# Router logits formed tile by tile, and router and experts in one block

**Trace summary.** How to read it: one execution, slowest core, us unless ns; L and a number is a source line. 1 busy time by engine, 2 the same in 40 slices (tenths; PEclk the granted TensorE clock), 3 DMA queues, 4 the chain that set the end, 5 groups by cost and what they waited for, 6 DMA issues and landing times. The chain is left out here.

```text
span 1735.1 us, 19494 instructions
## 1 busy us (share of the span) xinstructions
PE 1493.7 (86%) x7653; PEld 1233.3 (71%) x7653; DVE 983.2 (57%) x1329; ACT 770.5 (44%) x1138; POOL 114.0 (7%) x154
## 2 busy tenths in 40 slices
PE   5789689889899888499999599998998893999994
PEld 4567566677687656399998477786877482999983
DVE  3156446574545534589986522464245435798974
ACT  3222345364424424277775233332143422677761
POOL 1000011200000000112111000000000000011211
PEclk8899789988999999699999799999999996999997
DMA  6523031032251044489996522222311044699985
GB/s 184 89 75 100 2 100 46 4 98 73 83 216 57 25 150 155 150 307 374 371 364 235 175 98 94 76 73 103 131 63 59 4 180 154 231 369 377 362 320 199
DMA packets 109822, 274.44 MB, mean 158 GB/s; under 512 B 40722, under 2 KB 43171, under 8 KB 105123
## 3 DMA queue, kind: packets, MB, share of 16 engines
q1 hardware_dynamic: 73762, 201.60, 32.8%
q10 hardware_dynamic: 26464, 54.79, 9.1%
q0 software_dynamic: 9504, 16.80, 2.6%
HBM read 265.75 MB, written 25.17 MB: 168 GB/s over the span
## 5 line engine op out<-in xcount | busy, mean ns | idle before, releaser
L185 DVE TENSOR_TENSOR w_lo<-w_stage,w_hi 128x2048 fp32r<-128x2048 f32 (+2 forms) x42 | 89.7, 2148 | 244.2 <-ACT w_hi L175 227.1
L175 ACT ACTIVATE w_hi<-w_stage 128x2048 fp32r<-128x2048 f32 (+2 forms) x46 | 82.5, 1807 | 297.6 <-PE bank L239 201.2
L2716 ACT ACTIVATE w_lo<-e_room 128x1536 fp32r<-128x1536 f32 x60 | 89.3, 1489 | 84.0 <-DMA e_room<-in_moe_w_in 81.5
L2720 DVE TENSOR_TENSOR e_wi_lo<-e_room,w_hi 128x1536 fp32r<-128x1536 f32 x60 | 102.9, 1750 | 28.2 <-ACT w_hi L2716 28.2
L2720 DVE TENSOR_TENSOR e_wi_lo<-e_room,w_lo 128x1536 fp32r<-128x1536 f32 x60 | 105.3, 1755 | 18.0 <-ACT w_lo L2716 17.8
L199 DVE TENSOR_TENSOR w_lo<-w_stage,w_hi 128x2048 fp32r<-128x2048 f32 x32 | 73.3, 2289 | 64.4 <-ACT w_hi L193 37.2
L2716 ACT ACTIVATE w_hi<-e_room 128x1536 fp32r<-128x1536 f32 x60 | 86.9, 1499 | 33.0 <-PE bank L239 18.4
L193 ACT ACTIVATE w_hi<-w_stage 128x2048 fp32r<-128x2048 f32 x28 | 53.5, 1913 | 93.1 <-PE bank L239 62.2
L2835 PE MATMUL bank<-e_wi_lo,e_hx_hi 128*128 128x384 f32 x256 | 87.6, 342 | 0.0
L2834 PE MATMUL bank<-e_wi_lo,e_hx_hi 128*128 128x384 f32 x256 | 87.3, 341 | 0.0
L239 PE MATMUL bank<-w_hi,h_sg_hi 128*128 128x512 f32 x192 | 78.3, 408 | 8.9 <-PEq L2155 5.2
(11 more groups left out here) (521 smaller groups left out, 4070.3 us busy)
## 6 DMA issues: line engine op xcount, KB each, us to landing
e_room<-in_moe_w_in SPq DMA_DIRECT2D x128, 768.0 KB, 6.4
e_wo<-in_moe_w_out ACTq DMA_DIRECT2D x16, 1536.0 KB, 10.4
e_room<-in_moe_w_out ACTq DMA_DIRECT2D x14, 1536.0 KB, 10.6
w_stage<-in_x_wkv SPq DMA_DIRECT2D x16, 1024.0 KB, 5.2
w_stage<-in_sg_w_in SPq DMA_DIRECT2D x16, 1024.0 KB, 5.5
w_stage<-in_hyb_w_in SPq DMA_DIRECT2D x10, 1024.0 KB, 5.4
w_stage<-in_x_wq SPq DMA_DIRECT2D x8, 1024.0 KB, 5.0
w_stage<-in_x_wo SPq DMA_DIRECT2D x8, 1024.0 KB, 5.8
```

What stands on the lines that cost most here:

```text
L175: act.activation(self.w_hi[h][:, :, :cols], self.stage[h][:, :, :cols], ACT.Copy)\
L185: dve.tensor_tensor(self.w_lo[h][:, :, :cols], self.stage[h][:, :, :cols], self.w_hi[h][:, :, :cols], ALU.subtract).then_inc(self.lo_done[ ...
L2716: act.activation(self.hi[q], self.raw[q][:, :, :], ACT.Copy).then_inc(self.wi_his[q], 1)
L2720: dve.tensor_tensor(self.lo[q][:, :, :], self.raw[q][:, :, :], self.hi[q], ALU.subtract).then_inc(self.wi_los[q], 1)
```

**Old kernel.**

| what | us |
|---|---|
| median of 3 runs | 1740.51 (1735.09 to 1741.34) |
| the profiled execution's own time | 1736.91 |
| its span | 1735.1 |
| TensorE busy | 1493.7 (86%) |
| VectorE busy | 983.2 (57%) |
| ScalarE busy | 770.5 (44%) |
| eight transposes of tile 2, layer 0 (at 682.69) | 1.06 |
| granted clock 672 to 682, 682 to 693, 698.5 to 715, 715 to 725 | 1.00, 0.69, 0.50, 0.50 |
| DMA share 682 to 693, 698.5 to 715, 715 to 725 | 0.58, 0.23, 0.51 |
| TensorE busy in 698.5 to 715 | 0.76 of 16.5 |

**Computes.**

```python
def moe_ffn(h, router_w, router_b, w_in, w_out):
    t = h.reshape(B * S, D)
    logits = (t @ router_w).astype(jnp.float32) + router_b.astype(jnp.float32)
    probs = jax.nn.softmax(logits, axis=-1).reshape(B * S, N_GROUPS, EPG)
    g_idx = jnp.argmax(jnp.max(probs, axis=-1), axis=-1)
    g_sel = jax.nn.one_hot(g_idx, N_GROUPS, dtype=jnp.float32)
    in_group = jnp.einsum('tge,tg->te', probs, g_sel)
    top_p, top_e = lax.top_k(in_group, TOP_K)
    ...
    for e in range(N_EXPERTS):
        gu = t @ w_in[e]
        act = jax.nn.silu(gu[:, :D_EXPERT]) * gu[:, D_EXPERT:]
        y = y + gates[:, e:e + 1] * (act @ w_out[e])
```

**Modification.** The logits of a tile are now formed with the turned tokens as the stationary side and `router_w` as the 16 moving columns, so they come out token-major, one product per tile, placed between the transposes. The second product with `pick`, the copy `lgT` and the padding of `router_w` are gone. `moe_front` no longer opens a block: it returns its engines' parts as functions, and the block of `moe_experts` calls them first. The second `m.phase()` is gone, and the experts' tiles are allocated where the router's lie. ScalarE waits for `ready` (the lists are made) before it issues the load of expert 1's output weights.

```diff
-        with nc.Block() as block:
-            @block.tensor
-            def _(pe):
+        def tensor(pe):
                 res.pe(pe)
+            def route(t):
+                pe.wait_ge(hT_act, t + 1)
+                pe.wait_ge(hT_dve, t + 1)
+                if t == 0:
+                    pe.wait_ge(ins_in, 32)
+                for k in range(KD):
+                    ins = pe.matmul(m.psum[4][:, t * NE:(t + 1) * NE], hT[:, k, t * P:(t + 1) * P], rw[:, k, :],
+                                    start=k == 0, stop=k == KD - 1)
+                return ins
                 for t in range(T):
                     nt.turn(pe, t, [(hT_act, t - 1), (hT_dve, t - 1)] if t >= 2 else [])
-                pe.wait_ge(hT_act, T)
-                pe.wait_ge(hT_dve, T)
-                pe.wait_ge(ins_in, 32)
-                n = P // RWP
-                for r in range(KD // n):
-                    for j in range(n):
-                        k = n * r + j
-                        ins = pe.matmul(m.psum[0][j * RWP:(j + 1) * RWP, :], rw[:, k, :], hT[:, k, :], start=r == 0, stop=r == KD // n - 1)
-                ins.then_inc(lgT_ps, 1)
-                pe.wait_ge(made, MADE)
-                pe.wait_ge(lgT_out, 1)
-                for t in range(T):
-                    ins = pe.matmul(m.psum[1][:, t * NE:(t + 1) * NE], lgT[:, t * P:(t + 1) * P], pick[:, :], start=True, stop=True)
-                ins.then_inc(logits, 1)
+                if t == 0:
+                    pe.wait_ge(res.added, T + 1)
+                else:
+                    route(t - 1)
+            route(T - 1).then_inc(logits, 1)
...
             def _(act):
...
                 w.split_hi(act, 0, 1)
-                act.wait_ge(lgT_ps, 1)
-                act.activation(lgT[:, :], m.psum[0][:, :], ACT.Copy).then_inc(lgT_out, 1)
                 w.split_hi(act, 0, 3)
...
+    return RouterParts(sync, gpsimd, tensor, scalar, vector, ready)
...
-    m.phase()
...
         with nc.Block() as block:
             @block.sync
             def _(sp):
+                router.sync(sp)
...
             @block.gpsimd
             def _(pool):
+                router.gpsimd(pool)
...
             @block.tensor
             def _(pe):
+                router.tensor(pe)
...
             @block.scalar
             def _(act):
+                router.scalar(act)
...
+                act.wait_ge(router.ready, 1)
                 w.load_out(act, 1, wo[1])
...
             @block.vector
             def _(dve):
+                router.vector(dve)
```

More of the change, by code:

```diff
@@ L15 @@
+import collections
 from contextlib import ExitStack
@@ L2404, in sgu_layer @@
     return qT, kT, v
+RouterParts = collections.namedtuple("RouterParts", "sync gpsimd tensor scalar vector ready")
 def moe_front(m, layer, w, slots, wgt, meta, h_dram, first_o, o):
-    m.phase()
-    nc, a, nm = m.nc, m.a, f"r{layer}"
+    a, nm = m.a, f"r{layer}"
     OV = MAXB - NE
@@ L2421, in moe_front @@
         m.sb(t, f"{nm}_o_lo_room", [P, KD, S], side="right")
-        rw, rb, pick = tile("rw", [P, KD, RWP]), tile("rb", [P, NE]), tile("pick", [P, NE])
-        lgT = tile("lgT", [P, S])
+        rw, rb = tile("rw", [P, KD, NE]), tile("rb", [P, NE])
         ones, before = tile("ones", [P, P], BF16), tile("before", [P, P], BF16)
@@ L2445, in moe_front @@
         nt = NormTiles(m, f"{nm}_n", t, res, xn, gb)
-        (hT_act, hT_dve, stored, made, ins_in, dve_c, lgT_ps, lgT_out,
+        (hT_act, hT_dve, stored, made, ins_in, dve_c,
          logits, maxed, exped, counted, counts, placed, ids_ps, ready) = (m.psem(f"{nm}_{s}") for s in (
-            "hT_act", "hT_dve", "stored", "made", "ins_in", "dve", "lgT_ps", "lgT_out", "logits", "maxed", "exped", "counted", "counts", "placed", "ids_ps", "ready"))
-        MADE = 18
-        with nc.Block() as block:
[L2452 to L2461, removed]
-                for t in range(T):
[L2463 to L2494, removed]
-            @block.tensor
-            def _(pe):
-                res.pe(pe)
-                for t in range(T):
-                    nt.turn(pe, t, [(hT_act, t - 1), (hT_dve, t - 1)] if t >= 2 else [])
-                pe.wait_ge(hT_act, T)
-                pe.wait_ge(hT_dve, T)
-                pe.wait_ge(ins_in, 32)
-                n = P // RWP
-                for r in range(KD // n):
-                    for j in range(n):
-                        k = n * r + j
-                        ins = pe.matmul(m.psum[0][j * RWP:(j + 1) * RWP, :], rw[:, k, :], hT[:, k, :], start=r == 0, stop=r == KD // n - 1)
-                ins.then_inc(lgT_ps, 1)
-                pe.wait_ge(made, MADE)
-                pe.wait_ge(lgT_out, 1)
-                for t in range(T):
-                    ins = pe.matmul(m.psum[1][:, t * NE:(t + 1) * NE], lgT[:, t * P:(t + 1) * P], pick[:, :], start=True, stop=True)
-                ins.then_inc(logits, 1)
[L2516 to L2555, removed]
-                act.wait_ge(lgT_ps, 1)
-                act.activation(lgT[:, :], m.psum[0][:, :], ACT.Copy).then_inc(lgT_out, 1)
[L2558 to L2575, removed]
-                res.split_lo(dve)
-                w.split_lo(dve, 0, 0)
-                w.split_lo(dve, 0, 2)
-                res.add(dve, 0)
-                nt.normalize(dve, 0)
-                res.add(dve, 1)
-                nt.normalize(dve, 1)
-                res.add(dve, 2)
-                res.add(dve, 3)
-                nt.normalize(dve, 2)
-                keep(0)
-                nt.normalize(dve, 3)
-                for t in range(1, T):
-                    keep(t)
-                w.split_lo(dve, 0, 1)
-                dve.wait_ge(ins_in, 32)
-                dve.wait_ge(made, MADE)
-                dve.wait_ge(logits, 1)
-                link(dve.tensor_tensor(lg[:, :, :], m.psum[1][:, 0:T * NE].rearrange("p (t e) -> p t e", e=NE), row(rb, NE), ALU.add))
-                link(dve.tensor_reduce(gm[:, :, :], lg[:, :, :].rearrange("p t (g e) -> p t g e", e=EPG), AX.X, ALU.max))
-                link(dve.tensor_reduce(gb1[:, :], gm[:, :, :], AX.X, ALU.max))
-                dve.tensor_tensor(lg[:, :, :], lg[:, :, :], wide(gb1[:, :], NE), ALU.subtract).then_inc(maxed, 1)
-                link(dve.tensor_tensor(ge[:, :, :], gm[:, :, :], wide(gb1[:, :], NG), ALU.is_equal))
-                link(dve.tensor_tensor(ge[:, :, :], ge[:, :, :], row(g_row, NG), ALU.mult))
-                link(dve.tensor_reduce(gi[:, :], ge[:, :, :], AX.X, ALU.min))
-                link(dve.tensor_tensor(ge[:, :, :], row(g_row, NG), wide(gi[:, :], NG), ALU.is_equal))
-                link(dve.tensor_scalar(gmask[:, :, :], ge[:, :, :], 2.0, -2.0, ALU.mult, ALU.add))
-                dve.wait_ge(exped, 1)
-                link(dve.tensor_tensor(pm[:, :, :].rearrange("p t (g e) -> p (t g) e", e=EPG),
-                                       pr[:, :, :].rearrange("p t (g e) -> p (t g) e", e=EPG),
-                                       gmask[:, :, :].rearrange("p t g -> p (t g)").unsqueeze(2).to_broadcast([P, T * NG, EPG]), ALU.add))
-                for c in range(2):
-                    link(dve.tensor_reduce(top[:, c, :], pm[:, :, :], AX.X, ALU.max))
-                    link(dve.tensor_tensor(cand[:, :, :], pm[:, :, :], wide(top[:, c, :], NE), ALU.is_equal))
-                    link(dve.tensor_tensor(cand[:, :, :], cand[:, :, :], row(e_row, NE), ALU.mult))
-                    link(dve.tensor_reduce(ti[:, c, :], cand[:, :, :], AX.X, ALU.min))
-                    link(dve.tensor_tensor(oh[:, c], row(e_row, NE), wide(ti[:, c, :], NE), ALU.is_equal))
-                    if c == 0:
-                        link(dve.scalar_tensor_tensor(out=pm[:, :, :], in0=oh[:, 0], scalar=-4.0, in1=pm[:, :, :],
-                                                      op0=ALU.mult, op1=ALU.add))
-                dve.tensor_tensor(both[:, :, :], oh[:, 0], oh[:, 1], ALU.add).then_inc(counted, 1)
-                link(dve.tensor_tensor(sm[:, :], top[:, 0, :], top[:, 1, :], ALU.add))
-                link(dve.reciprocal(sm[:, :], sm[:, :]))
-                for c in range(2):
-                    dve.tensor_tensor(wgt[:, c * T:(c + 1) * T], top[:, c, :], sm[:, :], ALU.mult)
-                dve.wait_ge(counts, 1)
-                dve.tensor_tensor(sl[:, :, :, :].rearrange("p c t e -> p c (t e)"), oh[:, :, :, :].rearrange("p c t e -> p c (t e)"),
-                                  m.psum[2][:, 0:T * NE].unsqueeze(1).to_broadcast([P, 2, T * NE]), ALU.mult)
-                link(dve.tensor_tensor(nbx[:, :, :], m.psum[3][:, 0:NE].unsqueeze(2).to_broadcast([P, NE, T - 1]),
-                                       thr[:, :].unsqueeze(1).to_broadcast([P, NE, T - 1]), ALU.is_gt))
-                dve.tensor_reduce(rank[:, :, :].rearrange("p c t -> p (c t)"), sl[:, :, :, :].rearrange("p c t e -> p (c t) e"), AX.X, ALU.add)
-                link(dve.tensor_reduce(ov[:, :], nbx[:, :, :], AX.X, ALU.add))
```

(228 more changed lines are left out.)

**Effect.** The edit cost 0.67% of the run time.

The changed kernel takes 1752.15 us, median of 8 runs (1745.17 to 1756.21), against 1740.92 us (1733.38 to 1743.62, 8 runs) before. The ratio is 1.0067, 95% interval 1.0042 to 1.0092: slower by 0.67%, some 11 us. The forecast was 1734.5 us.

What follows compares the result with a forecast made beforehand. The path from last turned tile through logits, ranking and first gather to expert 0 was taken as the bound; 2 x (0.8 + 2.0) = 5.6 us off 1740.5 gave 1734.9, called 1734.5 us, range 1727 to 1741.

Steps and rivals of the forecast that it cites:

- A tile's product costs 2.06 us at the low clock, a gain near 0: Router logits: 16 instructions a tile priced from 8 in 1.03 us; about 6.2 us after the last transposes against 6.3.
- Tile 1's product stands ahead of the last transposes (2.06 us): Router logits on TensorE: this product adds 2.06 us to the 4.1 us of two tiles after the last transposes.
- If the clock holds, 3 us gained, of which about 2 are left: Router logits: half the time at the held clock; VectorE's weight split before the ranking leaves about 2; counted 0.8 a layer.
- The end of the block's boundary gives 2.5 us a layer, less 0.5 for the wo1 load: Router to expert 0: TensorE starts when the first gather lands, sharing engines with the wo1 load; 2.0 us a layer.
- What is won or lost reaches the end: Both layers' router stretch: the expert loop behind is a chain of its own, so what is won should reach the end.
- The strongest way to the other side: the wo1 load delays TensorE by 2 us a layer, the logits win nothing, 1744.5 us: Router to expert 0: wo1 load holds back the first gather, TensorE about 2 us later a layer; slower had chance 0.06.

**Why the prediction was wrong.**

The main cause of the measured slowdown: TensorE's new token-major logits. The whole four-tile product is 64 instructions, each with a 128-column f32 stationary side for 16 moving columns; at the granted clock of 0.50 (1.2 GHz) they take 3.43 us a tile, 13.7 us in the first layer, two tiles of it ahead of the last transposes. The old first product took 3.64 us in all at the same clock. The ranking on VectorE, and all behind it, starts 6.5 us later in layer 0 and 5.2 us later in layer 1. With the logits changed alone the kernel took 1750.78 us, 0.65% over the kernel before (0.47 to 0.83%), against 0.67% for the whole change.

- **"A tile's product costs 2.06 us at the low clock, a gain near 0"**: this step failed. It was scaled from eight instructions of the old second product that took 1.03 us, and they were taken to have run at the low clock. The granted clock just there was 1.00; the 0.69 that had been read was the mean of an 11 us window. At 0.50 the same number of such instructions takes 1.72 us (3.43 / 2). At the high clock 2.06 us a tile was right: the one product of the changed kernel that ran mostly at it, the first of the second layer, took 2.10 us. With 3.43 us a tile the reckoning as it stood gives 3 products of 3.43 or 10.3 us from the old end of the last transposes to the logits, against the 6.3 of before: 4 us lost a layer.
- **"Tile 1's product stands ahead of the last transposes (2.06 us)"**: too short as well. Tile 0's product also delays the third tile's transposes, as TensorE has no idle time from the first product on (idle before it 3.12 us, none later). And those transposes ran at the low clock now, 1.95 us instead of 1.06. With both, the last transposes of the first layer began 12.49 us after those of tile 1 instead of 6.31; that is 6.2 of the 6.5 us.
- **"If the clock holds, 3 us gained, of which about 2 are left"**: the direction was right, the size half. With 12 extra products in TensorE's idle time ahead of the first tile's product, layer 1 kept the high clock for most of the stretch and its ranking came 1.1 us earlier than before; the kernel took 1743.42 us. The clock does not hold by itself: in the changed kernel in the first layer it went to 0.55 and 0.50 as the first product began, and stayed there.
- **"The end of the block's boundary gives 2.5 us a layer, less 0.5 for the wo1 load"**: both terms were mis-sized. The 2.5 us came from the median time to landing of three gathers, 5.4 us, but TensorE waits for the first, which landed after 6.3 and 5.8 us in the kernel before. TensorE started 8.23 and 8.02 us after the gather's issue instead of 7.93 and 7.25. With the blocks merged and the old logits kept the kernel took 1741.44 us, ratio 1.0012 (0.9996 to 1.0027); with the 1536 KB load issued after the gather's landing TensorE started at 6.10 and 5.74 us, and the kernel took 1732.26 us, ratio 0.9969 (0.9951 to 0.9988). So the boundary was worth 1.8 and 1.5 us (7.93 to 6.10, 7.25 to 5.74), and the load costs the gather 2.2 to 2.3 us where 0.5 was reckoned, which is all the gain and a little more.
- **"What is won or lost reaches the end"**: held. The logits and the step from the gather to TensorE, over both layers, took 12.8 us longer in the traces, and the medians differ by 11.2.
- **"The strongest way to the other side: the wo1 load delays TensorE by 2 us a layer, the logits win nothing, 1744.5 us"**: the right mechanism for the gather, but the delay was 0.3 and 0.8 us, and the logits lose 5 to 6.5 us a layer. The measured slowdown fell where the forecast had put a chance of 0.06.

The Trainium skill, "TensorE: Matmul & The Clock Gate", section "LDWEIGHTS (loading the stationary operand)", says that a weight load's time goes by the number of stationary columns. The trace agrees in the direction only, with twice the time for four times the columns. At the low clock the 32-column loads of the old product had a median of 165 ns, the 128-column loads of the new one 333 ns. That section of the Trainium skill has the rule columns over 1.2, which by an estimate makes 107 ns of 128 columns; the instructions here start every 214 ns (3.43 us / 16), and the measurement decides.

The Trainium skill, "DMA: Bandwidth & Descriptors", section "Queues, rings and completion order", says that a DMA engine takes turns between the queues that have work for it, a packet at a time. The runs fit this but do not show the turns themselves: with the old logits in the merged block the first gather landed 8.3 us after its issue with the load issued 0.94 us ahead of it, and 6.1 us after it with the load issued behind.

**What to carry to other kernels.**

Read the granted clock of the very rows that a price is taken from, in a window of a microsecond or two, before scaling it; a mean over ten can hold both levels. In this kernel the skinny matrix was cheaper as the stationary side of a long product (3.64 us at the low clock, 1.92 at the high one, and 1.03 to turn the result) than as 16 moving columns behind 128-column weight loads (13.7 us at the low clock, and at the high one 7.4, an estimate from the 1.86 us a tile of the kernel with 12 extra products). When a barrier goes, look at which transfers it used to keep apart: here a large load, needed much later, took from the small gather on the path what the barrier had cost, and one wait put in the right place turned a null result into a gain.

**What was not expected of the hardware.**

TensorE shown busy without a gap is not TensorE at a high clock. In the changed kernel it was busy 3.00 of 3.00 us in two windows of layer 0, at a granted clock of 0.50, while the kernel before went from 0.50 to 1.00 at the end of its 512-column product of 3.64 us. In the changed kernel the clock fell after 3.12 us of idle time of TensorE; with extra products in that time it was 1.00 through the first product. There it fell to 0.50 within an unbroken run of such small products in layer 0 and held longer in layer 1. What decides this was not tested.

The same 16 instructions of the old first product took 3.64 us in the profiled execution of the kernel before, in both layers, and 1.92 us in those of the two merged kernels. So the clock moved this stretch of the same code by 1.7 us. Whether that goes with the merging of the blocks or only with the single execution is not shown, as each kernel has one trace.
